# PEER decoder layer on eight cores: last two gathers as whole rows, extra TensorE matmuls near the end, another order of two small sequences

## Chip, cores and metric

One Trainium2 chip, all eight cores, one launch. Each core computes the output of 32 of the 256 tokens from inputs that every core reads for itself; no core sends anything to another. The metric is device time in microseconds of the slowest core, as a median over runs.

## What is computed

One decoder layer on a 256 x 1024 residual stream in float32. The part before the change (an input projection, a block attention and a latent attention, a gated merge, an output projection and a layer norm that gives `h`) is the same in both kernels. What follows is where the change lies:

```python
def peer_ffn(h, w_q, sub_keys, u_tab, v_tab):
    ...
    experts = jnp.take_along_axis(cand_i, best_pos, axis=-1)
    gates = jax.nn.softmax(best_s, axis=-1).astype(h.dtype)
    ...
    def chunk(args):
        xc, ec, gc = args
        a = jnp.einsum('td,ted->te', xc, u_tab[ec])
        w = gc * jax.nn.gelu(a, approximate=False)
        return jnp.einsum('te,ted->td', w, v_tab[ec])
    ...
        r = DEEPNORM_ALPHA * h + peer_ffn(h, peer_w_q[i], peer_sub_keys[i], peer_u[i], peer_v[i])
        ple = jax.nn.sigmoid(r @ w_ple_gate[i] + b_ple_gate[i]) * (p[i] @ w_ple_proj[i])
        x = layer_norm(r + ple, ln2_g[i], ln2_b[i])
```

Each token picks 8 heads x 16 experts out of 16384; an expert is one row of `u` and one row of `v`, 1024 numbers each.

## The kernel before

**Layout.** A core's 32 tokens stand four times over the 128 partitions: partition `32 c + t` is token `t` in quarter `c`. Quarter `c` of the partitions holds the experts of heads `2c` and `2c + 1`, and 256 of the 1024 columns of every vector after the attention. A matmul of 32 columns of weights writes one quarter (`tile(bank, c, ...)`); the four of a step stand next to each other in TensorE's array. In the profile these read `128*32`, and a matmul with weights over the whole array reads `128*128`. Every float32 matmul shows as two records in the trace, so that a step of `quartered` (four matmuls) is 8 records.

**Gathers.** `uv` holds the `u` and `v` row of an expert side by side (8 KB). For each `g` of 32 GpSimd (POOL in the profile) issues an indirect DMA (line 320) that brings 128 such rows, 1 MB, into one of 8 slots `uv0` to `uv7`; from the ninth on it waits until the slot is free, which is `values_done` of gather `g - 8`. The last two (`LATE = 2`) are cut in halves of 4 KB rows: first the `u` halves of gathers 30 and 31, then their `v` halves, with row numbers that VectorE computes as twice the expert (lines 867 to 871, `half_row`). Then GpSimd issues the last five pieces of `w_ple_gate` (512 KB each, line 343) and the four of `w_ple_proj` (256 KB each, line 345), without any wait, on the same queue.

**Per gather.** VectorE (DVE) forms the dot product of the `u` rows with `h_rep` once the slot has arrived (line 896), ScalarE (ACT) the GELU of the 128 results (line 679), VectorE a scaled diagonal (`diagonal`, line 888), and TensorE (PE) four matmuls of that diagonal with the `v` half into bank 7 (line 550), which end with `values_done`. VectorE's order is dot(`g`), then diagonal(`g - 1`):

```python
                dve.wait_ge(uv_in[g % SLOTS], 16 * (g // SLOTS + 1))
                ...
                if g:
                    diagonal(g - 1)
```

**End.** After the last `values_done` VectorE forms `r` (line 903); TensorE transposes it (line 371), ScalarE and VectorE copy the two halves; `quartered` multiplies by `w_ple_gate` in 8 steps (line 365, "the logits"), each behind a wait for its piece; ScalarE takes the sigmoid (line 685). Then come four steps with `w_ple_proj` (line 566), two for each half of the columns, each behind its piece. VectorE multiplies and adds (lines 912 and 914), and the layer norm follows: TensorE sums over the quarters with one-column matmuls for the mean (line 573, both halves) and then for the squares (line 577, both halves), ScalarE the root (line 694), VectorE the result (lines 922 to 927), and SyncE writes it out (line 314).

Of the kernel before, what the change touches and what calls it, by code (L numbers as in the profile page):

```python
# [21 lines left out]
P = 128  # L22
D = 1024
# [5 lines left out]
DQ = D // Q  # L29
# [11 lines left out]
PH, NK, DKH, TK = 8, 128, 128, 16  # L41
# [2 lines left out]
PLE = 256  # L44
KP = PLE // P
EXPERTS = NK * NK
GATHERS = PH * TK // Q
SLOTS = 8
LATE = 2
EXPERTS_FROM = (0, TK // 2, TK)  # L50
PLE_EARLY = 3
WE = 4
HALVES = 2
# [10 lines left out]
U32 = mybir.dt.uint32  # L64
ALU = mybir.AluOpType
# [35 lines left out]
def memory(nc):  # L101

    m = {}
    base = -(-nc.sbuf_base // 32) * 32

    def put(name, shape, off, dt=F32):
        m[name] = nc.alloc_sbuf_tensor_at(name, shape, dt, offset=base + off)
        return off + -(-int(np.prod(shape[1:])) * 4 // 32) * 32


    a, b, c, d = 0, 32 * KB, 64 * KB, 84 * KB
# [40 lines left out]
    r = put("pq", [P, HQ, DKH], keys)  # L152
    r = put("pqT", [P, HQ, P], r)
    r = put("sims2", [P, HQ, NK], r)
    r = put("topv", [P, HQ, TK], r)
# [8 lines left out]
    r = put("eq", [P, 2, 2 * TK, TK], r)  # L164
    r = put("key", [P, 2, 2, TK], r)
    r = put("expert", [P, 2 * TK], r, U32)
    r = put("expert_last", [P, LATE], r)
    r = put("half_row", [P, 2, LATE], r, U32)
    r = put("ex", [P, 2, TK], r)
    r = put("gates", [P, 2 * TK], r)  # L170
    r = put("act", [P, GATHERS], r)
# [55 lines left out]
    "ckv_root cq_root std_ready std2_ready centred bias2_ready gate_exp gelu_ready ple_sig rT_even rT_odd "  # L227
    "zeroed consts_made ckv_ready k_roped q_roped ckvT_ready cqT_ready qm_roped nmax_ready gate_biased y_ready merged_ready "
    "mean_part var_part h_ready experts_ready gate_in dot_ready diag_ready r_ready mean2_part var2_part out_ready "
    "late_experts_ready out_written values_done dve_step").split()  # L230


def rope(nc, dve, dv, src, dst, tmp, table, heads, rot, done):
# [13 lines left out]
def program(nc, io):  # L247
# [15 lines left out]
    with ExitStack() as ctx:  # L263
        ps = [ctx.enter_context(nc.psum_tensor(f"bank{b}", [P, 512], F32)) for b in range(8)]
        s = {n: ctx.enter_context(nc.semaphore(n)) for n in SIGNALS}
        loaded = {n: [ctx.enter_context(nc.semaphore(f"{n}_piece{i}_in")) for i in range(count)] for n, count in PIECES.items()}
        v_in = [ctx.enter_context(nc.semaphore(f"late_v{i}_in")) for i in range(LATE)]
        uv_in = [ctx.enter_context(nc.semaphore(f"uv_slot{i}_in")) for i in range(SLOTS)]
        block = ctx.enter_context(nc.Block())

# [8 lines left out]
        def arrived(eng, name, k=0):  # L279

            steps = m[name].shape[1] // PIECES[name]
            if k % steps == 0:
                eng.wait_ge(loaded[name][k // steps], 16)
# [33 lines left out]
        @block.gpsimd  # L317
        def _(pool):
            def gather(dst, table, index, arrived):
                pool.indirect_dma_start(out=dst, out_offset=None, in_=table, in_offset=bass.IndirectOffsetOnAxis(ap=index, axis=0)  # L320
                                        ).then_inc(arrived, 16)


            for g in range(GATHERS - LATE):
                if g in EXPERTS_FROM:
                    pool.wait_ge(s["experts_ready"], EXPERTS_FROM.index(g) + 1)
                if g >= SLOTS:
                    pool.wait_ge(s["values_done"], g - SLOTS + 1)
                else:
                    pool.wait_ge(s["pq_full"], g // (SLOTS // 2) + 1)  # L330
                gather(m[f"uv{g % SLOTS}"][:], io["uv"], m["expert"][:, g:g + 1], uv_in[g % SLOTS])

            halves = io["uv"].rearrange("e (w d) -> (e w) d", w=2)
            pool.wait_ge(s["late_experts_ready"], 1)
            for w in range(2):
                for i in range(LATE):
                    g = GATHERS - LATE + i
                    pool.wait_ge(s["values_done"], g - SLOTS + 1)
                    gather(m[f"uv{g % SLOTS}"][:, w * D:(w + 1) * D], halves, m["half_row"][:, w, i:i + 1],
                           (uv_in[g % SLOTS], v_in[i])[w])  # L340

            for k in range(PLE_EARLY, KD):
                pool.dma_start(m["w_ple_gate"][:, k], io["w_ple_gate"][:, k]).then_inc(loaded["w_ple_gate"][k], 16)
            for k in range(HALVES * KP):
                pool.dma_start(m["w_ple_proj"][:, k], io["w_ple_proj"][:, k]).then_inc(loaded["w_ple_proj"][k], 16)

        @block.tensor
        def _(pe):
# [7 lines left out]
                                                m[name][:, k, :], start=(k == 0), stop=(k == KD - 1))  # L356
                last.then_inc(full, 1)

            def quartered(bank, at, cols, stationary, name, first=True, begin=0, steps=None):

                steps = m[name].shape[1] if steps is None else steps
                for k in range(steps):
                    arrived(pe, name, begin + k)
                    for c in range(Q):
                        last = nc.tensor.matmul(tile(bank, c, at, at + cols), stationary(k),  # L365
                                                m[name][:, begin + k, c * cols:(c + 1) * cols],
                                                start=(first and k == 0), stop=(k == steps - 1))
                return last

            def turn(bank, at, x, width=P):  # L370
# [171 lines left out]
            for c in range(Q):  # L542
                nc.tensor.matmul(tile(4, c, 0, DQ), cut(ident, c), rows[:, R_PLE, :], start=True, stop=False)

            for g in range(GATHERS):
                pe.wait_ge(s["diag_ready"], g + 1)
                if g >= GATHERS - LATE:
                    pe.wait_ge(v_in[g - GATHERS + LATE], 16)
                for c in range(Q):
                    last = nc.tensor.matmul(tile(7, c, 0, DQ), m["w_diag"][:, g % WE, :],  # L550
                                            m[f"uv{g % SLOTS}"][:, D + c * DQ:D + (c + 1) * DQ],
                                            start=(g == 0), stop=(g == GATHERS - 1))
                last.then_inc(s["values_done"], 1)

            pe.wait_ge(s["r_ready"], 1)
            for i in range(KQ):
                turn((1, 5)[i], 0, m["r"][:, i * P:(i + 1) * P]).then_inc(s["rT_full"], 1)
            pe.wait_ge(s["rT_even"], 1)
            pe.wait_ge(s["rT_odd"], 1)
            quartered(4, 0, DQ, of("rT"), "w_ple_gate", first=False).then_inc(s["logits_full"], 1)  # L560

            for i in range(HALVES):
                for k in range(KP):
                    arrived(pe, "w_ple_proj", i * KP + k)
                    for c in range(Q):
                        last = nc.tensor.matmul(tile(PROJ_BANKS[i], c, 0, HC), pT[:, k, :],
                                                m["w_ple_proj"][:, i * KP + k, c * HC:(c + 1) * HC],
                                                start=(k == 0), stop=(k == KP - 1))
                last.then_inc(s["proj_full"], 1)

            for i in range(HALVES):
                pe.wait_ge(s["mean2_part"], i + 1)
                last = nc.tensor.matmul(ps[0][:, 0:1], m["avg"][:], sums2[:, i:i + 1], start=(i == 0), stop=(i == HALVES - 1))
            last.then_inc(s["mean2_full"], 1)
            for i in range(HALVES):
                pe.wait_ge(s["var2_part"], i + 1)
                last = nc.tensor.matmul(ps[3][:, 0:1], m["avg"][:], squares2[:, i:i + 1], start=(i == 0), stop=(i == HALVES - 1))
            last.then_inc(s["var2_full"], 1)

        @block.scalar  # L580
        def _(act):
# [115 lines left out]
        def _(dve):  # L697
# [141 lines left out]
            for e in range(2):  # L839
# [22 lines left out]
                else:  # L862
                    top16([(cand, cand2, best, bpos)])
                    name_experts(e, 0, TK)

            last = slice(TK - LATE, TK)
            dv.done(nc.vector.scalar_tensor_tensor(out=m["expert_last"][:], in0=m["key"][:, 1, 0, last], scalar=float(NK),
                                                   in1=m["key"][:, 1, 1, last], op0=ALU.mult, op1=ALU.add))
            dv.wait(dve)
            dv.done(nc.vector.tensor_scalar(m["half_row"][:, 0, :], m["expert_last"][:], 2.0, None, ALU.mult))  # L870
            nc.vector.tensor_scalar(m["half_row"][:, 1, :], m["expert_last"][:], 2.0, 1.0, ALU.mult,
                                    ALU.add).then_inc(s["late_experts_ready"], 1)

            nc.vector.tensor_scalar(nbest, m["best"][:, :, 0], -1.0, None, ALU.mult).then_inc(s["gate_in"], 1)
            dve.wait_ge(s["gate_exp"], 1)
            dv.done(nc.vector.reciprocal(inverse, total))
# [6 lines left out]
            def diagonal(g):  # L883

                dve.wait_ge(s["gelu_ready"], g + 1)
                if g >= WE:
                    dve.wait_ge(s["values_done"], g - WE + 1)
                nc.vector.tensor_scalar(m["w_diag"][:, g % WE, :], tok, m["act_gelu"][:, g:g + 1], m["gates"][:, g:g + 1],  # L888
                                        ALU.mult, ALU.mult).then_inc(s["diag_ready"], 1)


            dve.wait_ge(s["hrep_ready"], 2)
            for g in range(GATHERS):
                dve.wait_ge(uv_in[g % SLOTS], 16 * (g // SLOTS + 1))
                u = m[f"uv{g % SLOTS}"][:, 0:D]
                nc.vector.scalar_tensor_tensor(out=u, in0=u, scalar=1.0, in1=m["h_rep"][:], op0=ALU.mult, op1=ALU.mult,  # L896
                                               accum_out=m["act"][:, g:g + 1]).then_inc(s["dot_ready"], 1)
                if g:
                    diagonal(g - 1)
            diagonal(GATHERS - 1)  # L900

# [126 lines left out]
```

## Time and profile before

| | us |
|---|---|
| median of 3 runs | 247.31 (247.15 to 247.43) |
| the profiled execution, its own time | 246.09 |
| its span, slowest core (cores 0 and 1) | 244.2 |
| spans of cores 2 to 7 | 243.3, 243.6, 243.2, 242.9, 243.7, 242.7 |
| busy on core 1: TensorE, VectorE, ScalarE, GpSimd | 146.2, 83.5, 41.3, 41.0 |

A span runs from a core's first to its last instruction; 1.9 us of the execution's 246.09 lie around the slowest span. Times in the trace are microseconds from the start of a core's span. The granted clock is TensorE's, as a share of 2.4 GHz: 1.00 is that level and 0.50 is 1.2 GHz.

### The profile page before, as it was taken

What the parts mean: (1) busy time and instruction counts of PE and PEld (TensorE: products, weight loads), DVE (VectorE), ACT (ScalarE), POOL (GpSimd) and SP (SyncE); (2) the same over time, 40 slices, a digit from 0 to 9 for tenths busy, and PEclk for the clock granted to TensorE, in tenths of its full rate; (3) what the DMA queues carried; (4) which work ended last, traced back from release to release, by engine and by line L of the source; (5) the groups of instructions that cost most, each with busy time, mean ns of one, the idle gap of its engine ahead of it and who ended that gap; (6) DMA issues with size and microseconds to landing.
All of it is one profiled execution on the core that took longest, in us unless ns stands there. A gap on an engine that the chain in (4) does not pass through costs nothing.

```text
span 244.2 us, 3041 instructions; the slowest of 8 cores (242.7 to 244.2 us)
## 1 busy us (share of the span) xinstructions
PE 146.2 (60%) x1253; PEld 66.5 (27%) x1253; DVE 83.5 (34%) x257; ACT 41.3 (17%) x111; POOL 41.0 (17%) x47
## 2 busy tenths in 40 slices
PE   0899999999978955765560073333333333325783
PEld 0663448447545521422130010000000000000233
DVE  1003004000311211107709884444444444447103
ACT  2014004103153430120030310000000000001131
POOL 0000000000000000000542044424333434840000
PEclk9997999999999885588555555555555555555575
DMA  7999999999999999999999999999999999999950
GB/s 231 281 330 352 338 348 357 347 338 343 341 326 331 333 352 334 339 346 352 328 347 326 341 329 334 353 331 331 349 334 352 345 342 345 339 315 328 329 180 21
DMA packets 10565, 78.88 MB, mean 323 GB/s; under 512 B 1204, under 2 KB 1332, under 8 KB 3252
## 3 DMA queue, kind: packets, MB, share of 16 engines
q1 hardware_dynamic: 4616, 41.47, 50.0%
q0 software_dynamic: 5936, 37.23, 44.8%
q8 instruction: 10, 0.16, 0.2%
q14 instruction: 3, 0.02, 0.1%
HBM read 78.56 MB, written 0.13 MB: 322 GB/s over the span
## 4 chain that ended last, share of the span: by engine, by line
DMA 47%; PE 35%; DVE 6%; issue 4%; POOL 4%; SPq 2%; ACT 2%; POOLq 0%; DVEq 0%; ACTq 0%
DMA uv<-uv_dram,expert 22%; DMA pwq<-pwq_dram 13%; PE bank L355 12%; DMA w_ple_proj<-w_ple_proj_dram 9%; PE bank L365 8%; PE bank L380 4%; DMA head<-head_dram 3%; POOL uv L320 2%; PE bank L550 2%; PE bank L371 2%; SPq L291 2%; PE bank L386 1%; PE bank L433 1%; PE bank L441 1%; DVE uv L896 1%
## 5 line engine op out<-in xcount | busy, mean ns | idle before, releaser
L550 PE MATMUL bank<-uv,w_diag 128*32 128x256 f32 x256 | 34.6, 634 | 65.1 <-DVE w_diag L888 64.6
L320 POOL DMA_INDIRECT uv<-uv_dram,expert x30 | 31.6, 1054 | 170.8 <-DVE expert L834 117.2
L896 DVE SCALAR_TENSOR_TENSOR uv<-uv,h_rep 128x1024 f32<-128x1024 f32 x32 | 39.2, 1226 | 40.7 <-DMA uv<-uv_dram,expert 40.1
L550 PEld LDWEIGHTS bank<-uv,w_diag 128*32 128x32 f32 x256 | 6.5, 140 | 93.2 <-DVE w_diag L888 91.9
L679 ACT ACTIVATE act_gelu<-act 128x1 f32<-128x1 f32 x32 | 6.5, 203 | 79.4 <-DVE uv L896 79.4
L365 PE MATMUL bank<-pwq,hT 128*32 128x256 f32 x128 | 11.8, 516 | 7.3 <-DMA pwq<-pwq_dram 5.2
L355 PE MATMUL bank<-w_k,head 128*128 128x512 f32 x32 | 15.7, 654 | 0.0
L380 PE MATMUL bank<-head 128*128 128x288 f32 x32 | 9.9, 476 | 7.2 <-DMA head<-head_dram 7.2
L355 PE MATMUL bank<-w_v,head 128*128 128x512 f32 x32 | 13.9, 592 | 0.0
L380 PEld LDWEIGHTS bank<-head 128*128 128x128 f32 x32 | 7.2, 229 | 9.4 <-DMA head<-head_dram 7.2
L888 DVE TENSOR_SCALAR w_diag<-consts,act_gelu,gates 128x32 f32<-128x32 f32 x32 | 9.6, 300 | 0.1
L355 PEld LDWEIGHTS bank<-w_k,head 128*128 128x128 f32 x32 | 6.6, 208 | 9.0 <-issue 9.0
L365 PEld LDWEIGHTS bank<-pwq,hT 128*32 128x32 f32 x128 | 4.3, 137 | 14.5 <-DMA pwq<-pwq_dram 7.5
L355 PEld LDWEIGHTS bank<-w_v,head 128*128 128x128 f32 x32 | 6.0, 190 | 7.2 <-issue 7.2
L365 PE MATMUL bank<-w_out,mergedT 128*32 128x256 f32 x64 | 5.5, 488 | 3.9 <-DMA w_out<-w_out_dram 3.5
L365 PE MATMUL bank<-w_gate,head 128*32 128x256 f32 x128 | 7.3, 380 | 0.0
L803 DVE MAX8 topv<-bank 128x8 f32<-128x128 f32 x4 | 1.0, 290 | 18.4 <-PE bank L535 18.4
L365 PE MATMUL bank<-w_ple_gate,rT 128*32 128x256 f32 x64 | 5.6, 515 | 0.8 <-ACT rT L583 0.4
L749 DVE RECIPROCAL small<-small 128x1 f32<-128x1 f32 x1 | 0.2, 164 | 17.1 <-ACT small L632 17.1
L320 POOL DMA_INDIRECT uv<-uv_dram,half_row x4 | 4.4, 1094 | 4.2 <-PE bank L550 3.7
L239 DVE TENSOR_TENSOR rope_tmp<-k,consts 128x128 f32<-128x128 f32 x2 | 0.6, 293 | 13.2 <-ACT k L583 13.1
L365 PEld LDWEIGHTS bank<-w_gate,head 128*32 128x32 f32 x128 | 4.1, 110 | 2.7 <-issue 0.2
(215 smaller groups left out, 163.0 us busy)
## 6 DMA issues: line engine op xcount, KB each, us to landing
w_gate<-w_gate_dram SPq DMA_DIRECT2D x2, 4096.0 KB, 38.1
pwq<-pwq_dram SPq DMA_DIRECT2D x8, 1024.0 KB, 24.9
w_br<-w_br_dram SPq DMA_DIRECT2D x2, 2048.0 KB, 22.2
w_out<-w_out_dram SPq DMA_DIRECT2D x4, 1024.0 KB, 19.4
w_ple_gate<-w_ple_gate_dram POOLq DMA_DIRECT2D x5, 512.0 KB, 19.9
head<-head_dram SPq DMA_DIRECT2D x2, 1088.0 KB, 8.1
w_k<-w_k_dram SPq DMA_DIRECT2D x2, 1024.0 KB, 13.8
w_q<-w_q_dram SPq DMA_DIRECT2D x1, 2048.0 KB, 20.8
```

The source lines that it names most:

```text
L291: sp.dma_start(m[name][:, k], io[name][:, k]).then_inc(loaded[name][i], 16)
L320: pool.indirect_dma_start(out=dst, out_offset=None, in_=table, in_offset=bass.IndirectOffsetOnAxis(ap=index, axis=0)).then_inc(arrived, 16)
L355: last = nc.tensor.matmul(ps[bank + n][:, 0:cols], m["xT"][:, k, n * P:(n + 1) * P], m[name][:, k, :], start=(k == 0), stop=(k == KD - 1))
L365: last = nc.tensor.matmul(tile(bank, c, at, at + cols), stationary(k), m[name][:, begin + k, c * cols:(c + 1) * cols], start=(first and k ...
L371: return nc.tensor.transpose(ps[bank][0:width, at:at + P], x, ident)
L380: last = nc.tensor.matmul(ps[n][:, 0:CKR], m["xT"][:, k, n * P:(n + 1) * P], m["w_ckv"][:, k, :], start=(k == 0), stop=(k == KD - 1))
L386: nc.tensor.matmul(ps[4 + i][:, :], m["rows4"][:, R_SEL:R_SEL + P], m["rows4"][:, i * 512:(i + 1) * 512], start=True, stop=True).then_inc( ...
L433: last = nc.tensor.matmul(ps[c // 2][:, c % 2 * T:(c % 2 + 1) * T], m["w_kv_up"][:, k, c * P:(c + 1) * P], m["ckvT"][:, k, :], start=(k == ...
L550: last = nc.tensor.matmul(tile(7, c, 0, DQ), m["w_diag"][:, g % WE, :], m[f"uv{g % SLOTS}"][:, D + c * DQ:D + (c + 1) * DQ], start=(g == 0 ...
L679: nc.scalar.activation(m["act_gelu"][:, g:g + 1], m["act"][:, g:g + 1], ACT.Gelu).then_inc(s["gelu_ready"], 1)
L888: nc.vector.tensor_scalar(m["w_diag"][:, g % WE, :], tok, m["act_gelu"][:, g:g + 1], m["gates"][:, g:g + 1], ALU.mult, ALU.mult).then_inc( ...
L896: nc.vector.scalar_tensor_tensor(out=u, in0=u, scalar=1.0, in1=m["h_rep"][:], op0=ALU.mult, op1=ALU.mult, accum_out=m["act"][:, g:g + 1]). ...
```

## The change

- `LATE` and all that belongs to it go: the half rows, their two sets of semaphores, three small VectorE instructions, two of the four indirect DMAs at the end. All 32 gathers take whole rows.
- `keep_warm(cols)` is a matmul of the identity with the first `cols` columns of `h_rep` into unused columns of bank 3; nothing reads them. Three with 256 columns follow the matmuls of each of gathers 24 to 30; one with 256 columns stands between each two of the 8 steps of the logits; one with 128 columns stands ahead of each of the four `w_ple_proj` steps.
- From the ninth gather on VectorE's diagonal(`g - 1`) stands ahead of the wait for gather `g`, instead of behind dot(`g`).
- The four sums of the second layer norm go mean, squares, mean, squares in place of mean, mean, squares, squares.

```diff
+WARM, WARM_FROM = 3, 24
...
-LATE = 2
...
-            for g in range(GATHERS - LATE):
+            for g in range(GATHERS):
...
-            halves = io["uv"].rearrange("e (w d) -> (e w) d", w=2)
-            pool.wait_ge(s["late_experts_ready"], 1)
-            for w in range(2):
-                for i in range(LATE):
-                    g = GATHERS - LATE + i
-                    pool.wait_ge(s["values_done"], g - SLOTS + 1)
-                    gather(m[f"uv{g % SLOTS}"][:, w * D:(w + 1) * D], halves, m["half_row"][:, w, i:i + 1],
-                           (uv_in[g % SLOTS], v_in[i])[w])
-
...
-            def quartered(bank, at, cols, stationary, name, first=True, begin=0, steps=None):
+            def quartered(bank, at, cols, stationary, name, first=True, begin=0, steps=None, between=None):
...
+                    if between and k < steps - 1:
+                        between(k)
...
+            def keep_warm(cols):
+                nc.tensor.matmul(ps[3][:, 256:256 + cols], ident, m["h_rep"][:, 0:cols], start=True, stop=True)
+
             for g in range(GATHERS):
                 pe.wait_ge(s["diag_ready"], g + 1)
-                if g >= GATHERS - LATE:
-                    pe.wait_ge(v_in[g - GATHERS + LATE], 16)
...
                 last.then_inc(s["values_done"], 1)
+                if WARM_FROM <= g < GATHERS - 1:
+                    for _ in range(WARM):
+                        keep_warm(DQ)
...
-            quartered(4, 0, DQ, of("rT"), "w_ple_gate", first=False).then_inc(s["logits_full"], 1)
+            quartered(4, 0, DQ, of("rT"), "w_ple_gate", first=False, between=lambda k: keep_warm(DQ)).then_inc(s["logits_full"], 1)
...
                 for k in range(KP):
+                    keep_warm(P)
                     arrived(pe, "w_ple_proj", i * KP + k)
...
             for i in range(HALVES):
+                first, final = i == 0, i == HALVES - 1
                 pe.wait_ge(s["mean2_part"], i + 1)
-                last = nc.tensor.matmul(ps[0][:, 0:1], m["avg"][:], sums2[:, i:i + 1], start=(i == 0), stop=(i == HALVES - 1))
-            last.then_inc(s["mean2_full"], 1)
-            for i in range(HALVES):
+                mean = nc.tensor.matmul(ps[0][:, 0:1], m["avg"][:], sums2[:, i:i + 1], start=first, stop=final)
+                if final:
+                    mean.then_inc(s["mean2_full"], 1)
                 pe.wait_ge(s["var2_part"], i + 1)
-                last = nc.tensor.matmul(ps[3][:, 0:1], m["avg"][:], squares2[:, i:i + 1], start=(i == 0), stop=(i == HALVES - 1))
-            last.then_inc(s["var2_full"], 1)
+                square = nc.tensor.matmul(ps[3][:, 0:1], m["avg"][:], squares2[:, i:i + 1], start=first, stop=final)
+            square.then_inc(s["var2_full"], 1)
...
-            last = slice(TK - LATE, TK)
-            dv.done(nc.vector.scalar_tensor_tensor(out=m["expert_last"][:], in0=m["key"][:, 1, 0, last], scalar=float(NK),
...
             for g in range(GATHERS):
+                if g >= SLOTS:
+                    diagonal(g - 1)
                 dve.wait_ge(uv_in[g % SLOTS], 16 * (g // SLOTS + 1))
...
-                if g:
+                if 0 < g < SLOTS:
                     diagonal(g - 1)
             diagonal(GATHERS - 1)
```

TensorE at the end of the program, before: the matmuls of the last gather, the transposes of `r`, the logits, and the two halves of `w_ple_proj`.

```order
L550 MATMUL bank7<-uv7_71,w_diag_107 32x256 x4
L371 MATMUL bank1<-consts_72,r_123 128x128
L371 MATMUL bank5<-consts_72,r_123 128x128
L365 MATMUL bank4<-w_ple_gate_63,rT_122 32x256 x32
L566 MATMUL bank2<-w_ple_proj_60,consts_72 32x128 x8
L566 MATMUL bank6<-w_ple_proj_60,consts_72 32x128 x8
```

The same with the change, from the extra matmuls behind gather 30 to the first step of the logits (L536 is `keep_warm`, L541 was L550, L353 was L365):

```order
L536 MATMUL bank3<-h_rep_80,consts_72 128x256 x3
L541 MATMUL bank7<-uv7_71,w_diag_105 32x256 x4
L361 MATMUL bank1<-consts_72,r_121 128x128
L361 MATMUL bank5<-consts_72,r_121 128x128
L353 MATMUL bank4<-w_ple_gate_63,rT_120 32x256 x4
L536 MATMUL bank3<-h_rep_80,consts_72 128x256
```

The last two rows come seven times over, and an eighth step follows without the second; then a `keep_warm` of 128 columns and a step of four `w_ple_proj` matmuls alternate four times. Where 32 + 16 narrow matmuls stood in one row, 11 wide ones now stand among them.

VectorE at the ninth gather, before (L896 is the dot, L888 the diagonal), where each diagonal belongs to the gather ahead of the dot above it:

```order
L896 SCALAR_TENSOR_TENSOR uv6_70,act_105<-uv6_70,h_rep_80 128x1024
L888 TENSOR_SCALAR w_diag_107<-consts_72,act_gelu_106,gates_104 128x32
L896 SCALAR_TENSOR_TENSOR uv7_71,act_105<-uv7_71,h_rep_80 128x1024
L888 TENSOR_SCALAR w_diag_107<-consts_72,act_gelu_106,gates_104 128x32
L896 SCALAR_TENSOR_TENSOR uv0_64,act_105<-uv0_64,h_rep_80 128x1024
```

With the change (L886 is the dot, L876 the diagonal), where two diagonals stand once, those of gathers 6 and 7, and from there on each belongs to the dot above it:

```order
L886 SCALAR_TENSOR_TENSOR uv6_70,act_103<-uv6_70,h_rep_80 128x1024
L876 TENSOR_SCALAR w_diag_105<-consts_72,act_gelu_104,gates_102 128x32
L886 SCALAR_TENSOR_TENSOR uv7_71,act_103<-uv7_71,h_rep_80 128x1024
L876 TENSOR_SCALAR w_diag_105<-consts_72,act_gelu_104,gates_102 128x32 x2
L886 SCALAR_TENSOR_TENSOR uv0_64,act_103<-uv0_64,h_rep_80 128x1024
```

## Rows read from the trace of the kernel before

**Rows 1.** The page, 40 equal slices of core 1: granted clock, DMA busy share (tenths).

```profile
PEclk9997999999999885588555555555555555555575
DMA  7999999999999999999999999999999999999950
```

**Rows 2.** Windows, core 1: length, engines' busy us, then granted clock, DMA share, GB/s.

```profile
89.00:121.00 32.00, 19.30 (x188) 8.37 (x176) 11.12 (x46) 2.52 (x7) 2.79 (x3) 0.67 1.00 342
...
186.00:208.00 22.00, 8.06 (x64) 1.42 (x56) 10.21 (x21) 1.42 (x7) 8.16 (x7) 0.50 0.98 346
...
230.00:235.00 5.00, 4.91 (x56) 2.55 (x56) 0.00 (x0) 0.00 (x0) 0.00 (x0) 0.64 0.92 303
235.00:238.40 3.40, 2.19 (x36) 0.70 (x39) 0.58 (x3) 1.89 (x4) 0.00 (x0) 0.81 0.17 67
```

**Rows 3.** Timeline, core 0, the end: start, length, what, [idle before, releaser].

```profile
204.88 1.22 DVE L896 SCALAR_TENSOR_TENSOR uv<-uv,h_rep 128x1024 f32<-128x1024 f32 x1 [1.80 <-DMA uv<-uv_dram,expert]
...
217.32 1.23 DVE L896 SCALAR_TENSOR_TENSOR uv<-uv,h_rep 128x1024 f32<-128x1024 f32 x1 [1.80 <-DMA uv<-uv_dram,expert]
...
227.95 1.08 PE L550 MATMUL bank<-uv,w_diag 128*32 128x256 f32 x8 [0.17 <-DMA uv<-uv_dram,half_row]
...
230.68 6.49 PE L365 MATMUL bank<-w_ple_gate,rT 128*32 128x256 f32 x64 [0.43 <-ACT rT L583]
...
238.94 0.47 PE L566 MATMUL bank<-w_ple_proj,consts 128*32 128x128 f32 x8 [0.17 <-DMA w_ple_proj<-w_ple_proj_dram]
...
239.48 0.29 DVE L912 TENSOR_TENSOR z<-ple,bank 128x128 f32<-128x128 f32 x1 [0.57 <-PE bank L566]
...
242.09 0.35 SPq L314 DMA_DIRECT2D out_dram<-y_out  x1
```

**Rows 4.** Timeline, core 1, the last dot product and what follows.

```profile
223.84 1.23 DVE L896 SCALAR_TENSOR_TENSOR uv<-uv,h_rep 128x1024 f32<-128x1024 f32 x1 [0.18 <-DMA uv<-uv_dram,half_row]
...
224.99 0.65 DVE L888 TENSOR_SCALAR w_diag<-consts,act_gelu,gates 128x32 f32<-128x32 f32 x2
...
225.75 1.08 PE L550 MATMUL bank<-uv,w_diag 128*32 128x256 f32 x8 [0.96 <-DVE w_diag L888]
```

**Rows 5.** Timeline, core 5, the end, at granted clock 1.00 from 228 on.

```profile
228.44 0.42 DVE L903 SCALAR_TENSOR_TENSOR r<-h,bank 128x256 f32<-128x256 f32 x1 [1.97 <-PE bank L550]
...
229.78 2.83 PE L365 MATMUL bank<-w_ple_gate,rT 128*32 128x256 f32 x48 [0.43 <-ACT rT L583]
...
235.05 0.64 PE L365 MATMUL bank<-w_ple_gate,rT 128*32 128x256 f32 x8 [1.21 <-DMA w_ple_gate<-w_ple_gate_dram]
235.76 0.38 ACT L685 ACTIVATE ple<-bank 128x256 f32<-128x256 f32 x1 [6.20 <-PE bank L365]
...
237.68 0.43 PE L566 MATMUL bank<-w_ple_proj,consts 128*32 128x128 f32 x8 [0.20 <-DMA w_ple_proj<-w_ple_proj_dram]
...
238.17 0.29 DVE L912 TENSOR_TENSOR z<-ple,bank 128x128 f32<-128x128 f32 x1 [0.55 <-PE bank L566]
```

**Rows 6.** Timeline, core 5, TensorE: narrow matmuls, then wide ones.

```profile
111.11 0.64 PE L535 MATMUL bank<-subk,pqT 128*32 128x128 f32 x16 [0.39 <-DMA subk<-subk_dram]
111.68 1.13 PE L517 MATMUL bank<-h,select 128*128 128x256 f32 x4
```

**Rows 7.** Timeline, core 1, TensorE: wide matmuls, then narrow ones.

```profile
56.27 3.70 PE L433 MATMUL bank<-ckvT,w_kv_up 128*128 128x256 f32 x16
59.81 3.60 PE L441 MATMUL bank<-w_kv_up,ckvT 128*128 128x512 f32 x8
63.34 1.51 PE L365 MATMUL bank<-w_q_up,cqT 128*32 128x192 f32 x32
```

**Rows 8.** Windows, core 0, TensorE busy, granted clock, DMA share, GB/s.

```profile
27.00:78.00 51.00, 48.71 (x444) 1.00 1.00 342
...
237.00:239.00 2.00, 1.53 (x32) 0.81 0.09 29
```

**Rows 9.** Windows, core 2, the same columns.

```profile
236.00:242.00 6.00, 3.26 (x52) 1.00 0.09 34
```

More of the change, by code:

```diff
@@ L166, in memory @@
     r = put("expert", [P, 2 * TK], r, U32)
-    r = put("expert_last", [P, LATE], r)
-    r = put("half_row", [P, 2, LATE], r, U32)
     r = put("ex", [P, 2, TK], r)
@@ L229 @@
     "mean_part var_part h_ready experts_ready gate_in dot_ready diag_ready r_ready mean2_part var2_part out_ready "
-    "late_experts_ready out_written values_done dve_step").split()
+    "out_written values_done dve_step").split()
 def rope(nc, dve, dv, src, dst, tmp, table, heads, rot, done):
@@ L266, in program @@
         loaded = {n: [ctx.enter_context(nc.semaphore(f"{n}_piece{i}_in")) for i in range(count)] for n, count in PIECES.items()}
-        v_in = [ctx.enter_context(nc.semaphore(f"late_v{i}_in")) for i in range(LATE)]
         uv_in = [ctx.enter_context(nc.semaphore(f"uv_slot{i}_in")) for i in range(SLOTS)]
@@ L864, in _ @@
                     name_experts(e, 0, TK)
-            last = slice(TK - LATE, TK)
-            dv.done(nc.vector.scalar_tensor_tensor(out=m["expert_last"][:], in0=m["key"][:, 1, 0, last], scalar=float(NK),
[L868 to L872, printed above, removed]
             nc.vector.tensor_scalar(nbest, m["best"][:, :, 0], -1.0, None, ALU.mult).then_inc(s["gate_in"], 1)
```

## Prediction

> **What bounds the kernel now.** I began with the page's slices [rows 1]: the DMA engines are busy for over nine tenths of every slice from the second to the one that ends at 238 us, while TensorE's granted clock lies at 0.50 from 116 us to 232 us. So the time is the time of the transfers, plus what is left to do once they end. The windows say how that end looks [rows 2]: 346 GB/s until 208 us, then 303, then 67 between 235.0 and 238.4 us, when only some of the 16 engines still have work.
>
> Then I read the end of core 0, one of the two slowest [rows 3], as a chain from the landing of the last gathered rows. That landing releases the last matmuls at 227.95. The last `w_ple_proj` piece lands 10.99 us later and releases its matmuls at 238.94, and VectorE starts on them at 239.48. From landing to there it is 11.53 us; the output is issued 2.61 us after that. On the way the logits took 6.49 us at clock 0.50 and were through at 237.2, with 1.7 us to spare before that last piece. TensorE's slow clock costs nothing there: **the transfers end last, and TensorE has slack**. That slack is what the change spends.
>
> **The change part by part.** L is the landing of the last gathered row. I cost the chain from L to VectorE's start on the second half at clock 1.00 and compare it with 11.53.
>
> 1. *Whole rows.* Before, the u halves of gathers 30 and 31 landed ahead of the v halves, so that at L only matmuls were left. Now the last dot product begins at L. From its start to its matmuls it is 225.75 - 223.84 = 1.91 us [rows 4]: dot, GELU, diagonal.
> 2. *Last value matmuls to r.* A group of 8 records at clock 1.00 releases its reader 235.76 - 235.05 = 0.71 us after its start, and from r to the first logits it is 229.78 - 228.44 = 1.34 us [rows 5].
> 3. *Logits.* 48 records, six steps, take 2.83 us at 1.00, the pipeline's end of 0.21 included (0.64 for one step less its pace of 0.43) [rows 5]: 0.44 a step, 3.5 us for 8. The last `w_ple_gate` piece lands 237.68 - 235.05 = 2.63 us ahead of the last `w_ple_proj` one [rows 5], at L + 8.4; with the extra matmuls TensorE comes there later and waits for none.
> 4. *The extra matmuls.* Wide matmuls of 256 columns take 3.54 us for 8, 0.44 each [rows 7]. Seven among the logits: 3.1 us. In the `w_ple_proj` part columns are half as many, so I halve both prices: 4 x 0.22 + 4 x 0.22 = 1.76 us. From the start of the last step to VectorE it is 238.17 - 237.68 = 0.49 us [rows 5], 0.27 more than the 0.22 counted.
> 5. *Changing between narrow and wide.* 16 narrow records of 128 columns, two steps of 0.22, are followed by wide ones 0.57 us after their start: 0.13 to 0.14 us more than the steps take [rows 6]. In the other direction eight wide records of 512 columns take 3.53 us up to the narrow ones, what 16 of 256 columns take before wide ones: nothing extra [rows 7]. Eleven wide matmuls stand between narrow steps. I take 0.14 for each once: 1.54 us; the bounds are 0 and, if both directions cost it, 3.1.
>
> The sum is 1.91 + 0.71 + 1.34 + 3.5 + 3.1 + 1.76 + 0.27 + 1.54 = 14.1 us against 11.53: 2.6 us more. TensorE takes over from the transfers as what ends last.
>
> On item 5 there is a rule in the Trainium skill, "TensorE: Matmul & The Clock Gate", Part 2: TensorE pulls the loading of the next weights ahead of matmuls in flight, so that it is hidden. By that rule item 5 is nothing and the whole is 1.1 us; [rows 6] speak against it and [rows 7] for it, so it stands as a rival below.
>
> What I cost at little or nothing:
> - *Transfers.* Bytes and their order up to L are the same. The halves are 4 KB rows like those of `w_ple_gate`; the 3.67 MB behind L came at 3.67 / 10.99 = 334 GB/s against 346 for whole rows [rows 2, 3], which for 2.1 MB is 0.2 us. I take 0.2 us earlier. Bounds: none at all, since another core may show no delay, and 1.3 us, as core 0 needed 227.95 - 217.32 = 10.63 us for its last three gathers against 3 x 3.11 by the pace of four before [rows 3].
> - *Issues.* Two indirect DMAs fewer on GpSimd, and slots that come free about 2.7 us earlier, since the diagonal no longer waits behind the next dot (one pace of 3.11 and a dot of 1.23, less GELU and diagonal). Nine pieces are queued earlier by as much. The queue is in order and never empty, so nothing lands earlier; if this cover were gone it would be a gain, see the third rival.
> - *Three matmuls behind each of gathers 24 to 30.* At 0.50 they and the value matmuls need about 3.6 us of a pace of 3.11, at 1.00 about 1.9. They lag by a few tenths of a microsecond until the clock rises and catch up before gather 31. The slots of gathers 30 and 31 depend on gathers 22 and 23, ahead of the first of them. They are why I take 1.00 for all that follows.
> - *Order of the sums.* The first squares are ready long before the second mean; at 1.00 the last square waits for ScalarE in both orders. Nothing; at 0.50 one matmul, 0.3 us.
> - *Three small VectorE instructions less* ahead of the first dot: hidden behind transfers already queued.
> - *The layer norm's matmuls at a higher clock:* nothing on core 0, which had it.
>
> So 2.4 us more. The profiled execution took 246.09, 1.22 below the median of 247.31; the sum gives 248.5 against its own time, and carried to the median **249.7 us**. A measurement here can tell about 0.2%, 0.5 us, from no change.
>
> **The rivals.**
> - *The wide weights load unseen.* Item 5 falls away: 1.06 - 0.2, some 0.9 us, 248.2 us. For it: [rows 7]. Against: [rows 6], the exact change of shape that comes eleven times.
> - *Clock 0.81.* Core 0 showed 0.81 when its clock rose at the end, as no other than its neighbour did: core 2 of the same die had 1.00 [rows 8, 9]. At 0.81 TensorE's 10 us of items 3 to 5 become 12.3: 2.3 us more, 252.0 us. It needs one core of eight, and the slowest counts. The Trainium skill's same page, Part 1, tells of a limiter at 13/16 of the clock once three cores of a die run dense matmuls. By it every core would pay this; but all eight cores' stretch from 27 to 78 us is denser than anything added here, and core 0 kept 1.00 in it [rows 8].
> - *The transfers come in earlier, and the time falls.* If queues did run dry unseen, earlier issues bring L forward. The gathers' stretch shows a DMA share of 0.98 against 1.00 before it [rows 2]; 2% of 32 paces of 3.11 is 2.0 us, and with the 1.3 us of whole rows L could come 3.3 us earlier: 2.6 - 3.3, so 246.6 us, and 245.1 by the first rival's chain. It decides from 3.1 us on (2.6 and the 0.5 that a measurement can tell), by that chain from 1.6. Against it: a gather needs many microseconds from issue to landing, so that more work was always queued.
> - *The extra matmuls don't raise the clock.* Then everything on TensorE costs double: some 9 us more than forecast, 259. But core 1's clock rose in the logits alone [rows 2], and busy time at 0.50 would be complete from gather 24 on.
>
> **How the numbers follow.** Forecast 0.42, unseen loads 0.18 (of which a part within 0.2%, as landings vary), clock 0.81 0.20, earlier transfers 0.17, no rise 0.03. Faster by over 0.2%: 0.17. Within: 0.09, from the first rival's lower end. Slower: 0.74. The range leaves out the doubled clock and the far end of the earlier transfers: 246.7 to 252.2.
>
> **What would show it.** In the changed profile the logits and their extra matmuls should take 7.5 to 8 us at 1.00 and end 1 to 2 us after the last `w_ple_proj` piece landed; no `w_ple_proj` step should wait for a DMA; the last dot should start at L and L should be within 0.5 us of 227.7; a wide matmul behind a narrow step should start 0.57 us after it where it is a step of 256 columns. It is wrong if `w_ple_proj` steps still wait for their pieces, if L is a microsecond or more earlier, or if wide and narrow together take 0.87 us a step.

## The result, and the profile after

The changed kernel took 253.59 us in the median (252.46 to 255.29, six runs) against 247.1 us (246.47 to 247.43) for the kernel before on the same chip: a ratio of 1.027 (1.0244 to 1.0297). It is slower, as forecast, but by 6.5 us and not by 2.4, and above the range's upper end of 252.2. The profiled execution took 253.43 us, its slowest span is that of core 2, 251.3 us.

Chips differ by up to 3 us in the kernel before, so each ratio below is against the kernel before on the same chip. Some executions of any of these kernels are a few per cent longer, with one die at a lower clock, and the ratios leave them out.

First the page's slices, now of core 2, which answer to [rows 1]:

```profile
PEclk9999999999999855586555555555555555888698
DMA  6999999999999999999999999999999999999600
```

The DMA engines are idle in the last two slices, 12.6 us, where before it was one slice. The clock no longer stays at 0.50 almost to the end: it is up from the 35th slice (214 us) on, but at 0.8, with a dip in the 38th (232.5 to 238.7 us).

The windows of core 2 give the dip its place (columns as in [rows 2]):

```profile
226.00:230.00 4.00, 2.58 (x18) 1.42 (x17) 2.10 (x6) 0.80 (x3) 0.00 (x0) 0.81 1.00 347
230.00:232.00 2.00, 1.21 (x10) 0.36 (x10) 0.63 (x2) 1.37 (x3) 0.00 (x0) 0.81 1.03 358
232.00:236.00 4.00, 3.82 (x20) 1.40 (x20) 0.08 (x1) 0.00 (x0) 0.00 (x0) 0.55 0.95 303
236.00:239.00 3.00, 3.00 (x22) 1.01 (x20) 0.00 (x0) 0.00 (x0) 0.00 (x0) 0.81 0.22 86
239.00:243.00 4.00, 4.00 (x39) 1.54 (x38) 0.00 (x0) 0.00 (x0) 0.00 (x0) 0.96 0.00 0
```

From 232 us on TensorE is busy without a break, while the transfers run out between 236 and 239 us. The granted clock is 0.81 already among the last gathers, falls to 0.50 as the logits begin (0.55 is the mean of that window), is back at 0.81 from 236 us and at 1.00 only from 240 us on.

The timeline of core 2 is the chain that [rows 3 to 5] gave for the kernel before (L886 is the dot, L353 the logits, L536 the extra matmul, L561 the `w_ple_proj` part, L902 VectorE's use of it):

```profile
228.12 1.22 DVE L886 SCALAR_TENSOR_TENSOR uv<-uv,h_rep 128x1024 f32<-128x1024 f32 x1 [1.29 <-DMA uv<-uv_dram,expert]
...
229.98 0.74 PE L541 MATMUL bank<-uv,w_diag 128*32 128x256 f32 x8 [0.56 <-DVE w_diag L876]
230.79 0.42 DVE L893 SCALAR_TENSOR_TENSOR r<-h,bank 128x256 f32<-128x256 f32 x1 [0.86 <-PE bank L541]
...
231.26 0.49 PE L361 MATMUL bank<-consts,r 128*128 128x128 f32 x2 [0.54 <-DVE r L893]
...
232.18 0.95 PE L353 MATMUL bank<-w_ple_gate,rT 128*32 128x256 f32 x8 [0.43 <-ACT rT L579]
...
233.06 1.22 PE L536 MATMUL bank<-h_rep,consts 128*128 128x256 f32 x2
...
234.21 1.08 PE L353 MATMUL bank<-w_ple_gate,rT 128*32 128x256 f32 x8
...
246.03 0.43 PE L561 MATMUL bank<-w_ple_proj,consts 128*32 128x128 f32 x8
...
246.53 0.29 DVE L902 TENSOR_TENSOR z<-ple,bank 128x128 f32<-128x128 f32 x1 [0.83 <-PE bank L561]
...
249.12 0.35 SPq L311 DMA_DIRECT2D out_dram<-y_out  x1
```

The last `w_ple_proj` step has no DMA as its releaser, where [rows 3] had one, and no such step waits for a DMA on any of the eight cores. From the last dot (L) to VectorE's start it is 246.53 - 228.12 = 18.41 us, against 11.53 before; from there to the output 2.59 against 2.61.

Cores 6 and 7 had the clock at 1.00 from the last gathers to the end of the chain, and show the chain without the clock's part. Core 6, TensorE and its weight loads (PEld), with the idle time of the loader in brackets:

```profile
227.93 1.22 DVE L886 SCALAR_TENSOR_TENSOR uv<-uv,h_rep 128x1024 f32<-128x1024 f32 x1 [0.77 <-DMA uv<-uv_dram,expert]
...
231.84 0.64 PE L353 MATMUL bank<-w_ple_gate,rT 128*32 128x256 f32 x8 [0.43 <-ACT rT L579]
232.41 0.30 PEld L536 LDWEIGHTS bank<-h_rep,consts 128*128 128x128 f32 x2 [0.41 <-issue]
232.41 0.70 PE L536 MATMUL bank<-h_rep,consts 128*128 128x256 f32 x2
233.03 0.16 PEld L353 LDWEIGHTS bank<-w_ple_gate,rT 128*32 128x32 f32 x8 [0.33 <-issue]
233.04 0.64 PE L353 MATMUL bank<-w_ple_gate,rT 128*32 128x256 f32 x8
233.60 0.30 PEld L536 LDWEIGHTS bank<-h_rep,consts 128*128 128x128 f32 x2 [0.41 <-issue]
...
244.03 0.29 DVE L902 TENSOR_TENSOR z<-ple,bank 128x128 f32<-128x128 f32 x1 [0.83 <-PE bank L561]
```

Here the chain is 244.03 - 227.93 = 16.10 us. A narrow step starts its wide matmul 232.41 - 231.84 = 0.57 us later, as forecast; but the wide matmul starts the next narrow step 233.04 - 232.41 = 0.63 us later, 0.19 more than its 0.44. The weight loader stands idle for "issue" ahead of each change: the new weights begin to load only as their own matmuls start, when those of the other shape are all but through.

**Where the 6.5 us come from,** core 2 against core 0 before: L is 228.12 against 227.95, 0.17 later; the chain at clock 1.00 is 16.10 against 11.53, 4.57 more; the clock costs another 18.41 - 16.10 = 2.31; the tail gives back 0.02. That is 7.03, of the 7.34 us between the two profiled executions; 0.07 lie between the output and the span's end and 0.24 outside the spans. The profiled execution of before lay 1.01 below that 247.1, the one of after 0.16 below its own median: 7.34 - 0.85 = 6.5.

### The profile page after: what moved, and what is told of

It reads as the page before. It is cut to its first block, busy times and chain, and to the rows that moved or that the text cites. A ratio compares the mean times of both kernels' runs of the same rounds, so it can differ in the third digit from the quotient of the medians.

```text
span 251.3 us, 3161 instructions; the slowest of 8 cores (248.7 to 251.3 us)
## 1 busy us (share of the span) xinstructions
PE 165.5 (66%) x1317; PEld 77.8 (31%) x1317; DVE 89.2 (35%) x254; ACT 41.3 (16%) x111; POOL 47.6 (19%) x45
## 4 chain that ended last, share of the span: by engine, by line
DMA 50%; PE 38%; issue 4%; DVE 2%; SPq 2%; POOL 2%; ACT 1%; POOLq 0%; DVEq 0%
DMA uv<-uv_dram,expert 34%; DMA pwq<-pwq_dram 13%; PE bank L343 11%; PE bank L353 10%; PE bank L370 4%; DMA head<-head_dram 3%; PE bank L536 3%; SPq L288 2%; POOL uv L317 2%; PE bank L541 2%; PE bank L361 2%; PE bank L376 1%; PE bank L423 1%; PE bank L431 1%; DVE w_diag L876 1%
## 5 line engine op out<-in xcount | busy, mean ns | idle before, releaser
L317 POOL DMA_INDIRECT uv<-uv_dram,expert x32 | 42.6, 1332 | 164.5 <-DVE expert L830 117.8
L541 PE MATMUL bank<-uv,w_diag 128*32 128x256 f32 x256 | 32.1, 595 | 57.0 <-DVE w_diag L876 57.0
L886 DVE SCALAR_TENSOR_TENSOR uv<-uv,h_rep 128x1024 f32<-128x1024 f32 x32 | 39.1, 1224 | 33.6 <-DMA uv<-uv_dram,expert 33.6
L541 PEld LDWEIGHTS bank<-uv,w_diag 128*32 128x32 f32 x256 | 6.4, 136 | 81.9 <-DVE w_diag L876 80.6
L536 PE MATMUL bank<-h_rep,consts 128*128 128x256 f32 (+1 forms) x64 | 22.1, 472 | 0.0
L353 PE MATMUL bank<-pwq,hT 128*32 128x256 f32 x128 | 13.1, 565 | 5.3 <-DMA pwq<-pwq_dram 5.3
L370 PE MATMUL bank<-head 128*128 128x288 f32 x32 | 10.9, 515 | 8.1 <-DMA head<-head_dram 8.1
L536 PEld LDWEIGHTS bank<-h_rep,consts 128*128 128x128 f32 x64 | 13.0, 229 | 10.1 <-issue 8.8
L876 DVE TENSOR_SCALAR w_diag<-consts,act_gelu,gates 128x32 f32<-128x32 f32 x32 | 13.6, 424 | 6.6 <-ACT act_gelu L675 6.5
L343 PE MATMUL bank<-w_k,head 128*128 128x512 f32 x32 | 14.0, 595 | 0.0
L353 PE MATMUL bank<-w_out,mergedT 128*32 128x256 f32 x64 | 7.1, 585 | 2.9 <-DMA w_out<-w_out_dram 2.4
L353 PEld LDWEIGHTS bank<-pwq,hT 128*32 128x32 f32 x128 | 4.7, 150 | 13.3 <-DMA pwq<-pwq_dram 8.7
L353 PE MATMUL bank<-w_gate,head 128*32 128x256 f32 x128 | 7.3, 380 | 0.0
L353 PE MATMUL bank<-w_ple_gate,rT 128*32 128x256 f32 x64 | 6.2, 462 | 0.4 <-ACT rT L579 0.4
L902 DVE TENSOR_TENSOR z<-ple,bank 128x128 f32<-128x128 f32 x2 | 0.6, 288 | 13.8 <-PE bank L561 13.8
```

The costliest lines, as they stand in the source:

```text
L343: last = nc.tensor.matmul(ps[bank + n][:, 0:cols], m["xT"][:, k, n * P:(n + 1) * P], m[name][:, k, :], start=(k == 0), stop=(k == KD - 1))
L370: last = nc.tensor.matmul(ps[n][:, 0:CKR], m["xT"][:, k, n * P:(n + 1) * P], m["w_ckv"][:, k, :], start=(k == 0), stop=(k == KD - 1))
L536: nc.tensor.matmul(ps[3][:, 256:256 + cols], ident, m["h_rep"][:, 0:cols], start=True, stop=True)
```

## Experiments

The theory that came out of this: two causes on TensorE's chain, (A) eleven changes of shape at 0.336 us each instead of 0.14, and (B) a clock that isn't 1.00. The rivals were that L is later because of the whole rows or the new orders, that the second half of the loss is the extra columns themselves, and that the clock is low because of the extra matmuls among the gathers.

**Without the 11 extra matmuls at the end** (the other 21 stay):

```diff
-            quartered(4, 0, DQ, of("rT"), "w_ple_gate", first=False, between=lambda k: keep_warm(DQ)).then_inc(s["logits_full"], 1)
+            quartered(4, 0, DQ, of("rT"), "w_ple_gate", first=False).then_inc(s["logits_full"], 1)
...
-                    keep_warm(P)
```

> The changed kernel without the 11 wide matmuls at the end; the 21 behind gathers 24 to 30 stay. Theory A (the 11 wide matmuls, with about 0.33 us for changing shape twice at each, are the cost): the logits take 3.5 us at clock 1.00 and wait for their pieces again, the last w_ple_proj piece ends the chain, 246.6 to 247.8 us. Rival B (whole rows and the late last dot are the cost): 250 us or more, since nothing of that is undone. Rival C (the granted clock is the cost): the logits run partly at 0.50 as in the changed kernel and the time lies near 248.5.

It took 250.04 us against 250.03: 0.9994 (0.9963 to 1.0026). The expected times were set down for a chip on which the kernel before takes 247; on this one it takes 250.03, so that only the ratio decides, and it is that of theory A. The whole loss hangs on those eleven matmuls: without them the clock's part goes too, since TensorE no longer ends last. The chain is 10.4 to 11.5 us, and the last pieces release TensorE again on seven cores, as on core 2:

```profile
238.79 0.42 PE L560 MATMUL bank<-w_ple_proj,consts 128*32 128x128 f32 x8 [0.24 <-DMA w_ple_proj<-w_ple_proj_dram]
```

So the whole rows, the orders and the 21 matmuls among the gathers together neither gain nor cost anything that this chip could tell.

**The same columns in narrow matmuls** at the end, four of 32 columns of weights in place of each wide one:

```diff
+            def keep_warm_narrow(cols):
+                for c in range(Q):
+                    nc.tensor.matmul(tile(3, c, 256, 256 + cols), cut(ident, c), m["h_rep"][:, 0:cols], start=True, stop=True)
```

> The changed kernel with each of the 11 wide matmuls at the end replaced by four narrow ones (one for each quarter of the array, the same columns, still read by nobody), so that TensorE streams as many columns and never changes shape. A: 11 x 0.33 = 3.6 us less, about 250.0 us; a step and its extra take 0.87 us at clock 1.00 where they took 1.20. If the change of shape costs nothing and the columns are all: 253.6, unchanged. C: the same 253.6 with the same fall of the clock.

The bank, the columns read and the place in the program are those of the wide ones; only the shape is another. The time settled nothing: four runs between 249.56 and 254.08 us (252.15 in the median). The chain settled it: 12.40 us on six of the eight cores, 13.94 and 14.08 on the two where the clock fell on the way. Core 0:

```profile
232.96 0.64 PE L353 MATMUL bank<-w_ple_gate,rT 128*32 128x256 f32 x8 [0.43 <-ACT rT L583]
233.18 0.37 PEld L540 LDWEIGHTS bank<-h_rep,consts 128*32 128x32 f32 x8
233.39 0.64 PE L540 MATMUL bank<-h_rep,consts 128*32 128x256 f32 x8
233.60 0.37 PEld L353 LDWEIGHTS bank<-w_ple_gate,rT 128*32 128x32 f32 x8
233.82 0.64 PE L353 MATMUL bank<-w_ple_gate,rT 128*32 128x256 f32 x8
```

A step follows a step after 0.43 us, and the weights load 0.21 us ahead of their matmuls, with no idle time. With equal columns and one shape the chain is 16.10 - 12.40 = 3.70 us shorter: eleven wide matmuls at 0.336.

**Two wide matmuls in each place** (a second `keep_warm` behind each):

> The changed kernel with two wide matmuls in each of the 11 places. A: the second one follows a wide one and costs its columns alone, 7 x 0.44 + 4 x 0.22 = 4.0 us at clock 1.00, up to 4.9 at 0.81: 257.5 to 258.5. If every wide matmul costs its whole 0.77 (0.55) us for other reasons than the change of shape: 7.6 us, 261. B: unchanged, 253.6.

258.8 us against 250.03: 1.0368 (1.031 to 1.0426). At clock 1.00 the chain is 20.02 us, 3.92 more than with one; the second matmul of each pair costs its columns, 7 x 0.44 + 4 x 0.22 = 3.96, and no change of shape. Two wide ones in a row keep the pace of [rows 7]; it is the boundary that costs.

**Without the 21 matmuls among the gathers** (`WARM = 0`), twice, on two chips:

> The changed kernel without the 21 wide matmuls behind gathers 24 to 30; the 11 at the end stay. A: the end's work is the same, only its first part runs at 0.50 on every core instead of on four of eight: 253.5 to 255.5 us. B: no change, 253.6. C: if the 21 hold the clock up, their loss costs over 3 us, 256.5 or more.

255.03 against 250.03: 1.0177 (1.0129 to 1.0224), on a chip where the kernel before ranged over 2.7 us.

> The changed kernel without the 21 wide matmuls behind gathers 24 to 30, again, beside the changed kernel itself. A: every core starts the logits at 0.50 and the chain is 18.2 to 19.7 us: 0.5 to 1.5 us slower than the changed kernel. Rival (the 21 matmuls themselves hold up the transfers): 0.5 us faster or more, with earlier last dot products.

255.06 against 247.12: 1.0325 (1.0303 to 1.0347), where the changed kernel itself took 253.76. The chain is 18.5 to 19.7 us, as the logits start at 0.50 on all cores. So these matmuls do raise the clock, and are not what pulls it down. They are worth 1.3 us by the medians, though the two intervals overlap.

**Neither the 21 nor the 11,** that is whole rows and the two orders alone:

> The changed kernel without any extra matmul: whole rows and the two other orders are left. A: the end chain at clock 0.50 is 1.9 + 1.1 + 1.6 + up to 6.9 of logits + 4 w_ple_proj steps, 12.5 to 13.3 us behind the landing of the last row against 11.5 before: 248 to 249 us. B: nearly all of the loss stays, 252 or more. If the last part of the logits speeds up as in some cores before: 247.5.

248.71 against 247.72: 1.0033 (1.0004 to 1.0062), 1.0 us slower.

**The two orders alone,** in the kernel before (the halves stay):

> The kernel before with nothing but the two orders changed (diagonal ahead of the next wait from the ninth gather on; sums mean, squares, mean, squares). A: 247.1, within 0.5 us. The rival that slots which come free earlier bring the transfers forward: 246.0 or less. The rival that the diagonals, now as long as 0.54 us beside GpSimd's indirect DMAs, which take 1.7 us beside them, cost time: 247.6 or more.

247.74 against 247.72: 0.9992 (0.9972 to 1.0011): nothing. By these two the whole rows cost about 1 us where no extra matmuls stand. I take it that they put the last dot ahead of a TensorE at 0.50; that wasn't tried by itself. The trace of the kernel without any extra matmul fits: all cores begin the logits at 0.50, on six of the eight no `w_ple_proj` step waits for a piece, so that TensorE ends last there, and on those six the tail takes 3.2 to 3.3 us in place of 2.6.

**The orders and the 21 matmuls, with the halves kept,** which I thought would win:

```diff
+                if WARM_FROM <= g < GATHERS - 1:
+                    for _ in range(WARM):
+                        keep_warm(DQ)
```

> The kernel before (half rows kept) with both orders and the 21 wide matmuls behind gathers 24 to 30, none at the end. A: the transfers still end last, 246.3 to 247.3 us, at best 0.6 us below the kernel before where the layer norm then runs at a higher clock. C: clearly faster than the kernel before, 246 or less.

A miss: 248.5 against 247.72, 1.0026 (1.0003 to 1.0048), slower if anything. The logits began at 1.00, but then TensorE waited for pieces, its clock was at 0.50 again when the layer norm came, and on four of the eight cores the tail took 2.83 us. That is 0.2 of the 0.8 us; the rest is open.

**Filling TensorE's waits around `r`,** to test (B). In the changed kernel TensorE has little to do from the last value matmuls to the first logits: it waits for `r`, transposes it, and waits for the copies. Two more unread matmuls, in those waits:

```diff
+            keep_warm(DQ)
             pe.wait_ge(s["r_ready"], 1)
...
+            keep_warm(P)
             pe.wait_ge(s["rT_even"], 1)
```

> The changed kernel with two more wide matmuls in TensorE's waits around r (256 columns while VectorE forms r, 128 columns while the two transposes are copied), so that TensorE idles less just ahead of the logits. If the granted clock fell there on four cores because TensorE had been idle or had only transposed, it stays at 0.81 or 1.00 through the logits and the time falls by about 1 us, to 252.6. If the fall comes whatever TensorE does: 253.6, or up to 0.3 more, and still some cores at 0.50 at 233 us.

252.76 against 247.72: 1.0191 (1.0144 to 1.0238). All eight cores had 1.00 through the logits, and all had the chain at 16.10. As the changed kernel hadn't run on that chip, both ran side by side on another:

> The changed kernel again, as a measure for the two that run beside it. Theory A (at clock 1.00 the chain from the last dot product to VectorE's start on the second half is 16.1 us on every core; cores whose clock falls while the logits run pay up to 2.3 us more): about 6 us above the kernel before, some cores with the 16.1 and some with 17 to 18.5.

> The changed kernel with two more wide matmuls in TensorE's waits around r, again, beside the changed kernel itself. A: all cores keep 1.00 through the logits and show 16.1 us; 1.0 to 2.3 us faster than the changed kernel. Rival (the earlier difference was one of chips): the same time as the changed kernel and some cores at 0.50.

The changed kernel: 253.76 against 247.12, 1.029 (1.0259 to 1.0321). With the fill: 252.26, 1.0223 (1.0195 to 1.0251), 1.5 us faster than without. Core 5 in windows, first without the fill, then with it:

```profile
226.00:230.00 4.00, 2.47 (x22) 1.22 (x14) 1.59 (x4) 1.34 (x2) 0.00 (x0) 1.00 1.01 353
230.00:232.00 2.00, 1.15 (x10) 0.52 (x10) 0.66 (x2) 0.63 (x3) 0.00 (x0) 0.60 0.97 342
232.00:236.00 4.00, 4.00 (x24) 1.34 (x20) 0.00 (x0) 0.00 (x0) 0.00 (x0) 0.50 0.87 309
```

```profile
226.00:230.00 4.00, 2.13 (x14) 1.21 (x14) 2.45 (x6) 0.68 (x3) 0.00 (x0) 1.00 0.99 349
230.00:232.00 2.00, 1.84 (x14) 0.93 (x14) 0.71 (x3) 1.49 (x3) 0.00 (x0) 1.00 1.04 367
232.00:236.00 4.00, 3.85 (x37) 1.55 (x38) 0.05 (x1) 0.00 (x0) 0.00 (x0) 1.00 0.92 312
```

Between 230 and 232 us TensorE was busy for 1.15 us without the fill and 1.84 with it. Without it the clock went from 1.00 to 0.50 on three cores of this chip (4, 5 and 7; chains of 17.63, 18.89 and 17.62 us), and from 0.81 to 0.50 on four of the first profile; with it on none of 16 in the logits. The two matmuls cost nothing: the chain is 16.10 with them and without. (One of the 16 shows 16.31: there the matmuls behind gather 30 ran late and held up the last value matmuls.)

**The fill, and no matmuls at the end,** the best of both:

> The changed kernel without the 11 wide matmuls at the end and with the two in TensorE's waits around r. A: TensorE's own chain is 16.1 - 7.7 = 8.4 us, less than the 11 us that the transfers behind the last row need, so the last w_ple_proj piece ends the chain and the time is that of the kernel before, within 0.6 us; it beats it only if the layer norm at 1.00 saves what cores at 0.50 pay there (0.6 us).

247.46 against 247.12: 1.0017 (1.0003 to 1.0031). It doesn't beat the kernel before. Core 4:

```profile
236.85 0.43 PE L562 MATMUL bank<-w_ple_proj,consts 128*32 128x128 f32 x8 [0.27 <-DMA w_ple_proj<-w_ple_proj_dram]
239.13 1.03 PE L562 MATMUL bank<-w_ple_proj,consts 128*32 128x128 f32 x16 [1.85 <-DMA w_ple_proj<-w_ple_proj_dram]
240.09 0.59 PE L570 MATMUL bank<-small,avg 128*128 128x1 f32 x2
```

TensorE waits 1.85 us for the next piece: the transfers end last again, and a faster TensorE is worth nothing. Just behind that wait its clock falls (1.00 up to 239.5 us, 0.50 from 240), and a sum of the layer norm takes 0.59 us where core 6 of the changed kernel needed 0.38.

## Why the prediction was right in its sign and wrong in its size

**What bounds, and the exchange: right.** TensorE took over from the transfers as what ends last; no `w_ple_proj` step waits for a piece, and removing the eleven matmuls gives all of the time back.

**Items 1 to 4: right.** At clock 1.00 the last dot reaches its matmuls after 1.85 us (forecast 1.91), these reach `r` after 0.71, `r` the logits after 1.35 (0.71 and 1.34). Steps, extra columns and the end together, with one shape, make the chain 12.40 us; the terms without item 5 add up to 12.59.

**Item 5, the change of shape: the step that failed.** I took 0.14 for each wide matmul; the runs show 0.336, 3.70 us in place of 1.54. The narrow-to-wide half, from [rows 6], measured 0.14 as read. The other half was read as free from [rows 7], whose wide matmuls have 512 columns; behind those of 256 columns that stand here it is 0.19. The bound of 3.1 for both directions was too low as well, since it gave the second the price of the first. The sign that the prediction had named says the same: the logits and their extra matmuls took 9.03 us at 1.00 (core 6, 231.84 to 240.87), not 7.5 to 8.

[rows 7] was also misread. I had set its 3.53 us beside 16 matmuls of 256 columns. Matmuls of 512 columns have a pace of their own in the same trace (kernel before, core 1, with the weight loader's row behind them):

```profile
42.40 13.90 PE L355 MATMUL bank<-w_v,head 128*128 128x512 f32 x32
56.13 0.28 PE L426 MATMUL bank<-small,avg 128*128 128x1 f32 x2
...
63.34 1.13 PEld L365 LDWEIGHTS bank<-w_q_up,cqT 128*32 128x32 f32 x32 [0.76 <-issue]
```

That is (56.13 - 42.40) / 32 = 0.429 each, 3.43 for eight, so the narrow matmuls began 0.10 us late, and the loader stood idle for 0.76 us ahead of them. Why it is 0.10 behind 512 columns and 0.19 behind 256 was not tried.

By the page of the Trainium skill, "TensorE: Matmul & The Clock Gate", Part 2, the next weights load while the matmuls run (it names conditions, of row groups and of a background buffer). The narrow row of the experiment agrees, 0.21 us ahead of the matmuls, and the rows of core 6 do not, with 0.41 and 0.33 us of idle loader at each change of shape. The first rival falls with it.

**"1.00 for all that follows": the other step that failed.** The slowest core lost 2.31 us to the clock, in two ways. Six of eight cores ran at 0.81 among the last gathers, which was my second rival, priced at 2.3. That the two figures agree is luck: cores 3 and 4 stayed at 0.81 until about 239.5 us, and their chains of 17.56 and 17.43 us put 0.81 alone at 1.3 to 1.5; the fall to 0.50 on cores 0, 1, 2 and 5 adds some 0.9. Core 3:

```profile
232.00:236.00 4.00, 4.00 (x30) 1.38 (x30) 0.00 (x0) 0.00 (x0) 0.00 (x0) 0.81 0.85 277
```

The 0.81 is not the kernel's alone: in the second profile of the same kernel no core shows 0.81 at the end, while all eight have a mean of 0.89 or 0.90 from 27 to 78 us, a stretch at 1.00 on all cores in the first. So [rows 8] were no argument against this rival: the same matmuls ran at 1.00 in one execution and below it in another. The Trainium skill's same page, "TensorE: Matmul & The Clock Gate", Part 1, tells of 13/16 for a whole die. Here the six cores are a whole die and half of the other. What decides when it comes is open. The second way I had not thought of: a fall to 0.50 around `r`, where TensorE idles and transposes, as the fill showed. I had argued from the matmuls among gathers 24 to 30, and not looked at what lies between them and the logits.

**The landing.** I took L 0.2 us earlier; it was 0.17 later on the slowest core. The cores of one execution differ by more (227.15 to 228.44 us in the changed kernel), so the sign isn't shown. The third rival, that the transfers come in earlier, did not happen; the orders alone change nothing, as costed. **No rise of the clock** did not happen either: without the 21 matmuls the logits start at 0.50 on all cores, with them four of eight cores stayed at 0.81 or 1.00, and the others fell only around `r`.

**The sum, corrected:** 12.40 of chain and 3.70 of changes of shape against 11.53 is 4.57; with 2.31 of clock and 0.17 of landing 7.05 on the path of the slowest core, and 4.57 alone is about what the kernel with the filled waits shows (252.26 - 247.12 = 5.1; the other half microsecond I can't assign).

## What to carry to other kernels

Matmuls that only keep TensorE's clock up belong into the waits of TensorE, where they cost nothing (16.10 us with and without), and not between steps that are on the path: there they cost their columns and, where their weights have another shape than the neighbours' (128x128 among 128x32 here), a load that doesn't run ahead. An engine with slack gains nothing by a higher clock, and loses as soon as what is added exceeds that slack. A row that shows an operation at another size neither fixes nor bounds its cost: read both directions of a change, at the size that comes in the kernel and beside the pace of that same size, before one is counted as nothing.

## What the runs showed that I had not expected

The price of a change of shape rises less than the columns do when the clock falls. A step and its wide matmul take 1.20 us at 1.00 (0.86 of columns, by the experiment with one shape), 1.41 at 0.81 (237.61 - 236.20 on core 2) and 2.16 at 0.50 (core 5 of the second profile, 231.54 to 233.70). With the columns scaled by the clock to 1.06 and 1.72 that leaves 0.34, 0.35 and 0.44.

With the new order of VectorE, the diagonal and GpSimd's next indirect DMA run at the same time, and both take longer. The groups of the page after:

```profile
L317 POOL DMA_INDIRECT uv<-uv_dram,expert x32 | 42.6, 1332 | 164.5 <-DVE expert L830 117.8
...
L876 DVE TENSOR_SCALAR w_diag<-consts,act_gelu,gates 128x32 f32<-128x32 f32 x32 | 13.6, 424 | 6.6 <-ACT act_gelu L675 6.5
```

Before, on the same core 2, a diagonal took 297 ns and the issue of a gather 1072 in the mean; now it is 424 and 1332. Where the diagonal stands at the end of the program, with no issue beside it, it takes 0.30 us still. The kernel with the two orders alone shows the same slowdown (418 and 1300 ns) and the time of the kernel before, so it is harmless here.
